# Stick-breaking attention inside a projection: when the weight pieces are turned

### What is the reference?

```python
def stick_breaking_block(q_blk, q_pos, k, v, k_pos, bias):
    z = (jnp.einsum('bqhd,bkhd->bhqk', q_blk, k) * (SB_HEAD_DIM ** -0.5) + bias[None, :, None, None])
    mask = k_pos[None, :] < q_pos[:, None]
    log_not = jnp.where(mask, jax.nn.log_sigmoid(-z), 0.0)
    between = lax.cumsum(log_not, axis=3, reverse=True) - log_not
    a = jnp.where(mask, jnp.exp(jax.nn.log_sigmoid(z) + between), 0.0)
    return jnp.einsum('bhqk,bkhd->bqhd', a, v)
...
proj = u @ w_in      # (1056, 1024) @ (1024, 3592)
```

### What was edited?

The planned time of a piece's turns is that of the first piece of its pair: pieces 0 and 1 of a tile share the planned time that piece 0 had, and pieces 2 and 3 that of piece 2. Neither the copies nor any other stream changes its planned time, and the instructions and the waits within each stream are the same.

```diff
         for m in range(self.COUNT):
             for n, (e, c0, c1) in enumerate(self.cuts(m)):
-                yield self.time(m, 23.82 + 1.48 * n)
+                yield self.time(m, 23.82 + 1.48 * (n - n % 2))
                 if c0 == 0:
                     pe.wait_ge(E("weighted"), 2 * m + e + 1)
                 at = self.pieces[m] + n
```

### Where does the old version spend its time?

One profiled execution on the slowest core, in us unless ns is written; L12 is line 12 of the kernel. 1 busy time (PEld: TensorE's weight loads), 2 busy tenths in 40 slices (PEclk: granted clock), 3 DMA queues, 4 the chain that ended last, 5 costly groups with the idle time before them and its releaser, 6 DMA issues. The chain is left out here.

```text
span 2361.5 us, 47384 instructions
## 1 busy us (share of the span) xinstructions
PE 2272.0 (96%) x18644; PEld 2019.1 (86%) x18644; DVE 1644.3 (70%) x2774; ACT 1057.1 (45%) x1919; POOL 48.9 (2%) x108
## 2 busy tenths in 40 slices
PE   7999999999999999999969999899999999999998
PEld 7999999987879888888858866578999999997786
DVE  7766766656885487677657898657676766655886
ACT  7322222234554667566645555435522323233453
POOL 0000000000000100000010001010000000000000
PEclk9999999999999999999979999899999999999999
DMA  5343333365463233233258878723243432437454
GB/s 161 103 137 117 108 128 102 116 214 187 134 187 108 63 75 69 54 59 74 37 153 294 277 254 310 235 79 118 59 159 102 130 121 87 151 116 237 128 166 153
DMA packets 356274, 328.40 MB, mean 139 GB/s; under 512 B 103929, under 2 KB 264057, under 8 KB 356112
## 3 DMA queue, kind: packets, MB, share of 16 engines
q1 hardware_dynamic: 356112, 326.16, 44.5%
HBM read 254.63 MB, written 71.47 MB: 138 GB/s over the span
## 5 line engine op out<-in xcount | busy, mean ns | idle before, releaser
L1242 PE MATMUL a_q<-a_uh,a_p_hi 128*128 128x352 f32 x672 | 233.6, 348 | 0.6 <-ACT a_xp L1333 0.6
L1244 PE MATMUL a_q<-a_uh,a_p_lo 128*128 128x352 f32 x672 | 216.6, 322 | 0.0
L1243 PE MATMUL a_q<-a_ul,a_p_hi 128*128 128x352 f32 x672 | 216.1, 322 | 0.0
L1242 PEld LDWEIGHTS a_q<-a_uh,a_p_hi 128*128 128x128 f32 x672 | 126.6, 188 | 23.5 <-issue 21.6
L1243 PEld LDWEIGHTS a_q<-a_ul,a_p_hi 128*128 128x128 f32 x672 | 127.1, 189 | 0.1
L1244 PEld LDWEIGHTS a_q<-a_uh,a_p_lo 128*128 128x128 f32 x672 | 126.2, 188 | 0.0
L884 PE MATMUL c_q<-c_b_hi,c_a_hi 128*128 128x512 f32 x264 | 105.4, 399 | 3.9 <-DVE c_a_lo L783 3.0
L884 PE MATMUL a_q<-a_b_hi,a_a_hi 128*128 128x512 f32 x264 | 103.7, 393 | 3.2 <-DVE a_a_lo L783 3.0
L885 PE MATMUL c_q<-c_b_hi,c_a_lo 128*128 128x512 f32 x264 | 104.7, 396 | 0.0
L886 PE MATMUL c_q<-c_b_lo,c_a_hi 128*128 128x512 f32 x264 | 104.6, 396 | 0.0
L886 PE MATMUL a_q<-a_b_lo,a_a_hi 128*128 128x512 f32 x264 | 102.9, 390 | 0.0
(11 more groups left out here) (735 smaller groups left out, 7635.9 us busy)
## 6 DMA issues: line engine op xcount, KB each, us to landing
b_page<-in_cache_k SPq DMA_DIRECT2D x128, 256.0 KB, 4.2
b_page<-in_cache_v SPq DMA_DIRECT2D x128, 256.0 KB, 4.3
a_w_raw<-in_ffn_gu SPq DMA_DIRECT2D x44, 512.0 KB, 5.1
c_w_raw<-in_ffn_gu SPq DMA_DIRECT2D x44, 512.0 KB, 5.0
a_a_raw<-hid_rows SPq DMA_DIRECT2D x66, 256.0 KB, 2.7
c_a_raw<-hid_rows SPq DMA_DIRECT2D x66, 256.0 KB, 2.7
a_p_raw<-in_w_in SPq DMA_DIRECT2D x28, 512.0 KB, 4.2
a_raw_d<-in_ffn_d SPq DMA_DIRECT2D x11, 1024.0 KB, 5.0
```

The source lines that it names most:

```text
L1242: nc.tensor.matmul(self.pm[at % 2][:, 0:TB], wh, self.uh[t][:, c], start=(c == 0), stop=False)
L1243: nc.tensor.matmul(self.pm[at % 2][:, 0:TB], wh, self.ul[t][:, c], start=False, stop=False)
L1244: mm = nc.tensor.matmul(self.pm[at % 2][:, 0:TB], wl, self.uh[t][:, c], start=False, stop=(c == KC - 1))
```

### How long did it take before?

| what | value |
|---|---|
| time, median of 3 runs | 2364.03 us (2361.04 to 2366.49) |
| the profiled execution: its own time, its span | 2363.2 us, 2361.5 us |
| granted TensorE clock, mean over the span | 0.988 |
| busy share: TensorE, VectorE, ScalarE | 96%, 70%, 45% |
| TensorE busy from 800 to 1205 us | 392.1 of 405.0 us |
| VectorE busy, ScalarE busy, in the same stretch | 283.7 us, 261.7 us |

### Faster or slower?

The kernel needs nearly the same time, 0.24% more.

| what | before | with the change |
|---|---|---|
| time, median of 12 runs each | 2364.32 us | 2370.65 us |
| ratio to before (95% interval) | | 1.0024 (1.0014 to 1.0033), slower by 3.3 to 7.8 us |
| the profiled execution: its time, its span | 2363.2 us, 2361.5 us | 2366.92 us, 2365.2 us |
| the projection stretch: from the row of line 1577 near 893 us to the last row of line 1581 | 312.76 us (893.65 to 1206.41) | 320.25 us (893.10 to 1213.35) |

The kernel became slower.

What follows compares the result with a forecast made beforehand. The prediction took TensorE to bound the kernel from about 800 to 1205 us. Pairing saves about 0 us, earlier copies give 1 us back and two places lose 1 us: no change, 2364 us, range 2357 to 2370.

Steps and rivals of the forecast that it cites:

- A break in the projection has no fixed price for TensorE: In TensorE's stream, a turn costs 0.11 us alone or in pieces of four, so 48 pairs save about 0 us.
- About 10 us of TensorE's waits for VectorE could come back at most: TensorE's turns wait for VectorE's second-bank copies and weighted rows, about 10 us in all, the most that could come back.
- six of 0.7 us: In tiles of two pieces, six waits of 0.7 us on the second head's weights were said to be there already.
- Earlier copies give 1 us back: Second and fourth pieces come 1 to 1.5 us earlier, so part of VectorE's 32.3 us of waits goes; 1 us gained.
- 1 us lost in two places, the fourth piece and the second head of short tiles: Fourth piece loses a trio or two of cover; two-piece tiles need the second head's weights at once; 1 us lost together.
- The strongest slower way: 16 tiles wait 0.5 us more, 2372 us: Where VectorE's second-bank copy is late, 16 four-piece tiles each wait 0.5 us more: 8 us, 2372 us; chance of slower 0.20.

### Why was the prediction wrong?

The forecast was no change, 2364 us, with 2357 to 2370 as the range; measured was 2370.65 us, 0.65 us outside, and slower by 3.3 to 7.8 us (95% interval).

**The main cause.** TensorE turns the attention weights of a tile in two or four pieces, alternately into two PSUM banks, with matmuls of the projection between them. The change takes those matmuls away from in front of a tile's fourth piece. That piece needs the second PSUM bank, which VectorE frees when it has copied the second piece, and in four of the 16 tiles of four pieces VectorE gets to that copy late, because scans, convolution taps or other work stand ahead of it in its order. TensorE then stands still: three new pauses of 1.29, 0.72 and 0.74 us and one that grew from 2.35 to 3.28 us, 3.68 us in all. At the longest, TensorE's granted clock fell to half for 3.4 to 6.8 us. The stretch in which the attention is woven into the projection, 312.76 us before, became 6.27 to 7.49 us longer in two profiles: 1.5 to 1.6 us came in the tile of the first pause, 1.2 and 0.9 us in those of the next two, 2.2 or 3.3 us in that of the longest, 0.5 us in two short tiles near the end, and next to nothing elsewhere. Shown by taking it apart: with the old order for only these four pieces the kernel took 2365.43 us (1.0005 of before, 0.9996 to 1.0014), with every other pair kept; with only these four pieces moved the kernel before took 2367.97 us (1.0018, 1.0008 to 1.0029).

The steps, one by one:

- *A break in the projection has no fixed price for TensorE, so turning the pieces in 48 pairs saves nothing there.* Right: eight turns in a row cost 0.87 us, 0.11 us a turn, as in pieces of four.
- *About 10 us of TensorE's waits for VectorE could come back at most.* Miscounted: the rows behind it list weight loads and matmuls, so a pause stands there twice. Of matmuls alone it was 2.35 us of waits for copies, in one pause, and 1.70 us in three for weighted rows, not six of 0.7 us.
- *Earlier copies give 1 us back.* Wrong: nothing came back. VectorE's waits for turns fell from 32.3 to 18.1 us, but VectorE wasn't the limit; with the four late pieces alone put back in their old place, the stretch was still 0.93 us longer than before.
- *1 us lost in two places, the fourth piece and the second head of short tiles.* This is the step that failed, by size: the term for the fourth piece was an allowance of at most 1 us, taken from no row. The fourth piece lost 3.68 us in pauses, and with only those four pieces moved the stretch grew by 5.57 us, the clock included. The second place, where a tile of two pieces needs its second head's weighted rows at once, lost nothing to speak of: those waits went from 4.2 to 4.4 us.
- *The strongest slower way: 16 tiles wait 0.5 us more, 2372 us.* The mechanism was the right one, though the forecast did not go by it. Its total near the measured 2370.65 us is luck: it was four tiles, with pauses 0.72 to 1.29 us longer each, and a fall of the clock.

What could have been read ahead: in the kernel before, one fourth piece already waited 2.35 us for that copy, and the six operations of convolution taps in front of it took 4.16 us of VectorE. Two trios of projection matmuls, 0.96 us, were all the cover between the third and the fourth piece, and the pause grew by 0.93 us when they left. The forecast read the waits as sums over the whole stage: 5.7 us for copies, and 32.3 us in which VectorE waited for turns. Such totals say nothing of the tiles where VectorE is the late one.

Two pages of the Trainium skill bear on this. "TensorE: Matmul & The Clock Gate", in its section on the array's architectural detail, says that VectorE's and ScalarE's queues are strictly first in, first out. The trace agrees: with the change the late copy ran at 1127.15 us behind the taps, though the block with its turns began at 1120.18 and lasted 1.04 us. "Perfetto Trace Analysis", section Matmuls, advises to rotate independent groups of matmuls through different PSUM banks, so that the copy out of one overlaps the next group. The trace agrees with its purpose, and shows what it needs: when 0.96 us of other matmuls left, the pause for the copy grew from 2.35 to 3.28 us although two banks were taken in turn.

Still open: how much of the time is pauses and how much is clock. With only the longest pause lengthened, the stretch grew by 2.27 us (0.97 of it pause; the rest, 1.30, came with the clock down for 3.4 us), yet the time read 0.9997 of before (0.9986 to 1.0008). With only the three other pieces moved, and no fall of the clock, it read 1.0014 (1.0003 to 1.0024). So the three shorter pauses show in the time, and the clock's part is not shown there.

### What carries over to other kernels?

When work is drawn together in an engine's order, ask what the work between was covering: a block that alternates over two buffers needs as much cover before its second use of a buffer as the slowest release of that buffer takes. Read that release place by place, where the releasing engine is late, not from a sum of waits over the stage. And moving the late copy of one buffer can pass the pause on to the next user: with it ahead of the taps, a pause of 3.28 us before the fourth piece became one of 1.83 us before the sums.

### What did the runs show of the hardware?

- The granted clock of TensorE separates the pauses: with pauses of 3.27, 3.28, 3.32 and 3.32 us at the same place it fell to half (1.2 GHz) in four profiles of four, and with 2.32, 2.35 and 2.35 us it stayed up in three of three. At the lower level a trio of projection matmuls took 0.88 us instead of 0.48. With nearly equal pauses it was down for 6.8 us in one profile, where it fell 1.0 us before the pause ended, and for 3.4 us in three, where it fell 0.1 to 0.9 us behind the first matmul after the pause.
- A turn of 128 by 128 elements in fp32 has a row of 0.27 us, but costs TensorE's stream 0.11 us at the upper level, alone or in a row of eight.
